# Plain fp32 matmuls for queries, keys and values in place of three fp32r passes

## What was changed

Queries, keys and values are made by plain fp32 matmuls, one for each block. ScalarE writes the weights and the turned tokens as fp32 copies to the places of the high parts (`wq_at`, `h_T`); the low parts and the subtractions of VectorE for them are gone, and so are their semaphores. A new semaphore `wq_ready` tells that a weight tile is copied, and `proj_ready` counts the tiles of `w_o` alone. The output projection, the feed-forward blocks and the products with the values keep their three passes.

```diff
--- before.py
+++ after.py
@@ -53,8 +53,6 @@
 O_UNITS = 16
 R_QKV = 0
 R_O = R_QKV + 2 * QKV_UNITS
-S_QKV = 0
-S_O = S_QKV + 24
 
 N_FFN1, N_MIX, N_FFN2, N_FINAL = 0, TT, 2 * TT, 3 * TT
 N_FFN = [N_FFN1, N_FFN2]
@@ -161,7 +159,8 @@
     x_res = at("x_res", 0, [P, TT, D])
     hT = at("hT", 32, [P, 2, 2, KD, HALF], F32R)
     w = at("w", 96, [P, 6, 2, KD * P], F32R)
-    w_k = w[:, :, :, :].rearrange("p s v (k c) -> p s v k c", k=KD)
+    wq_at = at("wq_at", 96, [P, 6, 2, KD, P])
+    h_T = at("h_T", 32, [P, 2, 2, KD, HALF])
     stage_qkv = at("stage_qkv", 144, [P, 2, KD, P])
     k_T = at("k_T", 152, [P, 2, T])
     stage_o = at("stage_o", 160, [P, 2, D])
@@ -273,6 +272,7 @@
 
         proj_hi = sem("proj_hi")
         proj_ready = sem("proj_ready")
+        wq_ready = sem("wq_ready")
         ring_full = sem("ring_full")
         ring_free = sem("ring_free")
 
@@ -292,7 +292,6 @@
         last_scaled = sem("last_scaled")
         last_finished = sem("last_finished")
         turned = sem("turned")
-        hT_hi_done = sem("hT_hi_done")
         hT_ready = sem("hT_ready")
         dve_step = sem("dve_step")
         b_o_added = sem("b_o_added")
@@ -511,7 +510,7 @@
             def load_qkv(n):
 
                 if n >= 2:
-                    sp.wait_ge(proj_ready, S_QKV + n - 1)
+                    sp.wait_ge(wq_ready, n - 1)
                 kind, i, e = QKV_TILES[n % 12]
                 dst = stage_qkv[:, n % 2]
                 if kind == "q":
@@ -523,7 +522,7 @@
             def load_wo(m):
 
                 if m >= 2:
-                    sp.wait_ge(proj_ready, S_O + m - 1)
+                    sp.wait_ge(proj_ready, m - 1)
                 _, i, dh = o_group(m // 2)
                 for s in range(2):
                     for f in range(2):
@@ -602,12 +601,6 @@
                                        stop=(last and n == len(parts) - 1 and v == 2),
                                        skip_group_check=True)
                 return mm
-
-            def columns(slot_, half, ks):
-
-                return [((w_k[:, slot_, 0, k, :], w_k[:, slot_, 1, k, :]),
-                         (hT[:, half, 0, k, :], hT[:, half, 1, k, :]))
-                        for k in ks]
 
             def turn_block(q, v):
 
@@ -761,23 +754,24 @@
                 r = R_QKV + half * QKV_UNITS + j
                 if j == 0:
                     pe.wait_ge(hT_ready, 4 * half + 4)
-                    pe.wait_ge(proj_ready, S_QKV + 12 * half + 2)
+                    pe.wait_ge(wq_ready, 12 * half + 2)
                 pe.wait_ge(ring_free, r + 1)
                 slots = slice(QKV_SLOT[0], QKV_SLOT[1] + 1, QKV_SLOT[1] - QKV_SLOT[0])
-                three_passes(banks[4 + r % RING][:, 0:KV_DIM],
-                             [((hT[:, half, 0, k, j * P:(j + 1) * P], hT[:, half, 1, k, j * P:(j + 1) * P]),
-                               (w_k[:, slots, 0, k, :], w_k[:, slots, 1, k, :]))
-                              for k in range(KD)], True, True).then_inc(ring_full, 1)
+                for k in range(KD):
+                    mm = pe.matmul(banks[4 + r % RING][:, 0:KV_DIM], h_T[:, half, 0, k, j * P:(j + 1) * P],
+                                   wq_at[:, slots, 0, k, :], start=k == 0, stop=k == KD - 1, skip_group_check=True)
+                mm.then_inc(ring_full, 1)
 
             def qk_unit(half, j, part=None):
 
                 r = R_QKV + half * QKV_UNITS + j + 2
                 if part != 1:
-                    pe.wait_ge(proj_ready, S_QKV + 12 * half + j + 1)
+                    pe.wait_ge(wq_ready, 12 * half + j + 1)
                     pe.wait_ge(ring_free, r + 1)
                 ks = range(KD) if part is None else range(4 * part, 4 * part + 4)
-                mm = three_passes(banks[4 + r % RING][:, :], columns(QKV_SLOT[j % 3], half, ks),
-                                  part != 1, part != 0)
+                for k in ks:
+                    mm = pe.matmul(banks[4 + r % RING][:, :], wq_at[:, QKV_SLOT[j % 3], 0, k, :], h_T[:, half, 0, k, :],
+                                   start=k == 0, stop=k == KD - 1, skip_group_check=True)
                 if part != 0:
                     mm.then_inc(ring_full, 1)
 
@@ -788,7 +782,7 @@
                 rows = slice(j * P, (j + 1) * P)
                 r = R_O + half * O_UNITS + n
                 if j == 0:
-                    pe.wait_ge(proj_ready, S_O + 2 * group + 2)
+                    pe.wait_ge(proj_ready, 2 * group + 2)
 
                 pe.wait_ge(o_ready, 8 * half + 4 * heads + j + 1)
                 pe.wait_ge(ring_free, r + 1)
@@ -956,7 +950,7 @@
                     if q and b < 2:
                         act.wait_ge(v_split_done, 16)
                     elif q and b == 2:
-                        act.wait_ge(proj_ready, S_O + 16)
+                        act.wait_ge(proj_ready, 16)
                     elif b == 3:
                         act.wait_ge(hn_done, N_FFN[q] + 6)
                         if q:
@@ -1137,16 +1131,16 @@
 
                 if n >= 3:
                     act.wait_ge(ring_full, qkv_done(n - 3))
-                hi_of(stage_qkv[:, n % 2], w_k[:, QKV_SLOT[n % 3], 0])
+                act.activation(wq_at[:, QKV_SLOT[n % 3], 0], stage_qkv[:, n % 2], ACT.Copy).then_inc(wq_ready, 1)
 
             def norm_back(t):
                 act.wait_ge(turned, t + 1)
                 if t == 4:
                     act.wait_ge(down_full, 28)
                 for h in range(2):
-                    act.activation(hT[:, t // 4, 0, 4 * h:4 * h + 4, (t % 4) * P:(t % 4 + 1) * P],
-                                   banks[2 * (t % 2) + h][:, :].rearrange("p (k c) -> p k c", k=4), ACT.Copy
-                                   ).then_inc(hT_hi_done, 1)
+                    ins = act.activation(h_T[:, t // 4, 0, 4 * h:4 * h + 4, (t % 4) * P:(t % 4 + 1) * P],
+                                         banks[2 * (t % 2) + h][:, :].rearrange("p (k c) -> p k c", k=4), ACT.Copy)
+                ins.then_inc(hT_ready, 1)
 
             def square_mix(t):
                 act.wait_ge(down_free, 20 + t + 1)
@@ -1735,18 +1729,6 @@
                                   ).then_inc(sink_ready, 1)
 
 
-            def lo_qkv(n):
-                lo_of(S_QKV + n, stage_qkv[:, n % 2], w_k[:, QKV_SLOT[n % 3], 0], w_k[:, QKV_SLOT[n % 3], 1])
-
-            def norm_back(t):
-                for h in range(2):
-                    dve.wait_ge(hT_hi_done, 2 * t + h + 1)
-                    rows = slice((t % 4) * P, (t % 4 + 1) * P)
-                    ins = dve.tensor_tensor(hT[:, t // 4, 1, 4 * h:4 * h + 4, rows],
-                                            banks[2 * (t % 2) + h][:, :].rearrange("p (k c) -> p k c", k=4),
-                                            hT[:, t // 4, 0, 4 * h:4 * h + 4, rows].bitcast(F32), ALU.subtract)
-                ins.then_inc(hT_ready, 1)
-
             def take_v(half, j):
                 r = R_QKV + half * QKV_UNITS + j
                 dve.wait_ge(ring_full, r + 1)
@@ -1781,31 +1763,19 @@
             down_lo_of(0, 75)
             down_lo_of(0, 76)
             norm_mix(2)
-            norm_back(0)
             norm_mix(3)
-            norm_back(1)
-            lo_qkv(0)
-            lo_qkv(1)
-            norm_back(2)
-            norm_back(3)
             for j in range(4):
                 add_down(0, 6, j)
             norm_mix(4)
             take_v(0, 0)
-            lo_qkv(2)
             norm_mix(5)
             take_v(0, 1)
             norm_mix(6)
             take_v(0, 2)
             norm_mix(7)
             take_v(0, 3)
-            lo_qkv(3)
             for n in range(2, 12):
-                if n < 6:
-                    norm_back(n + 2)
-                lo_qkv(n + 2)
                 take_qk(0, n)
-            lo_qkv(14)
 
             def maxima(u):
 
@@ -1857,7 +1827,7 @@
 
             def lo_wo(m):
                 slot_ = o_slots(m // 2)[m % 2]
-                lo_of(S_O + m, stage_o[:, m % 2, :], w[:, slot_, 0, :], w[:, slot_, 1, :])
+                lo_of(m, stage_o[:, m % 2, :], w[:, slot_, 0, :], w[:, slot_, 1, :])
 
             def add_o(half, n):
                 r = R_O + half * O_UNITS + n
@@ -1869,7 +1839,6 @@
 
             for j in range(4):
                 take_v(1, j)
-            lo_qkv(15)
             tile = 2
             for u in range(8):
                 maxima(u)
@@ -1881,8 +1850,6 @@
                 inverses(u)
                 if u >= 1:
                     take_probs(u - 1)
-                for n in SPLIT_AHEAD[u]:
-                    lo_qkv(n)
                 take_qk(1, tile)
                 tile += 1
                 if u == 7:
```

## What the kernel has to compute

```python
def rmsnorm(x, w):
    y = x * lax.rsqrt(jnp.mean(x * x, axis=-1, keepdims=True) + 1e-6)
    return y * w

def swiglu(h, w_gate, w_up, w_down):          # w_gate, w_up: 1024 x 2816
    return (jax.nn.silu(h @ w_gate) * (h @ w_up)) @ w_down

def sink_window_attention(h, w_qkv, b_qkv, sinks, w_o, b_o):
    qkv = h @ w_qkv + b_qkv                   # 1024 x 1536
    q, k, v = jnp.split(qkv, [1024, 1280], axis=-1)   # 16 heads of q, 4 of k and v, 64 wide
    # chunks of 64 tokens; each sees itself and the chunk before
    scores = jnp.einsum('bcqkgd,bcskd->bckgqs', q, kb) / 8
    probs = jax.nn.softmax(jnp.concatenate([scores, sink], axis=-1), axis=-1)[..., :-1]
    o = jnp.einsum('bckgqs,bcskd->bcqkgd', probs, vb)
    return o.reshape(bsz, seq, 1024) @ w_o + b_o

x = x + 0.5 * swiglu(rmsnorm(x, ffn1_norm), ...)
x = x + sink_window_attention(rmsnorm(x, mix_norm), ...)
x = x + 0.5 * swiglu(rmsnorm(x, ffn2_norm), ...)
out = rmsnorm(x, final_norm)
```

## The kernel as it stood

| | before |
|---|---|
| time, median of 2 runs | 1596.6 us (1596.28 to 1596.92) |
| time of the profiled execution (its span) | 1594.2 us |
| TensorE busy, matmuls | 1573.1 us (99%), 7432 instructions |
| TensorE busy, weight loads | 1310.2 us (82%) |
| VectorE busy | 1054.3 us (66%) |
| ScalarE busy | 688.0 us (43%) |
| GpSimd busy | 58.9 us (4%) |
| chain of waits | TensorE 95%, VectorE 2%, DMA 1%, ScalarE 1% |

### Profiler output for the unedited kernel

How to read it: one execution, slowest core, us unless ns; L and a number is a source line. 1 busy time by engine, 2 the same in 40 slices (tenths; PEclk the granted TensorE clock), 3 DMA queues, 4 the chain that set the end, 5 groups by cost and what they waited for, 6 DMA issues and landing times.

```text
span 1594.2 us, 21762 instructions
## 1 busy us (share of the span) xinstructions
PE 1573.1 (99%) x7432; PEld 1310.2 (82%) x7432; DVE 1054.3 (66%) x1811; ACT 688.0 (43%) x1422; POOL 58.9 (4%) x52
## 2 busy tenths in 40 slices
PE   6999999999999999999999999999999999999998
PEld 5888888888888888888888888888888888888886
DVE  7965556565468755953678777766555555497666
ACT  7433333333244444633566655433333333344454
POOL 0000000000000000050222100000000000000000
PEclk9999999999999999999999999999999999999999
DMA  5343222222485333443222422332333332874343
GB/s 175 112 138 120 99 99 99 99 99 99 152 329 186 112 95 97 126 102 83 53 55 66 161 91 80 112 119 99 99 111 115 114 111 73 299 244 137 94 133 119
DMA packets 157735, 195.59 MB, mean 123 GB/s; under 512 B 43617, under 2 KB 96993, under 8 KB 157665
## 3 DMA queue, kind: packets, MB, share of 16 engines
q1 hardware_dynamic: 157520, 194.42, 37.8%
q10 hardware_dynamic: 144, 0.26, 0.0%
HBM read 145.89 MB, written 48.76 MB: 122 GB/s over the span
## 4 chain that ended last, share of the span: by engine, by line
PE 95%; DVE 2%; DMA 1%; ACT 1%; issue 1%; SPq 0%; DVEq 0%; ACTq 0%
PE bank L601 92%; PE bank L822 1%; PE bank L836 1%; DMA stage_u<-in_ffn_w_up 1%; PE bank L631 1%; PE bank L750 0%; DVE hn L1390 0%; DVE raw L1506 0%; DMA a_raw<-hidden_forms 0%; ACT forms L939 0%; DVE slot L1454 0%; DVE forms L1427 0%; ACT x_res L945 0%; ACT slot L966 0%; DVE w L1362 0%
## 5 line engine op out<-in xcount | busy, mean ns | idle before, releaser
L601 PE MATMUL bank<-forms,slot 128*128 128x512 f32 x3744 | 852.1, 389 | 0.7 <-DVE forms L1427 0.3
L601 PEld LDWEIGHTS bank<-forms,slot 128*128 128x128 f32 x3744 | 701.8, 188 | 147.4 <-issue 1.4
L601 PE MATMUL bank<-b_ring,a_ring 128*128 128x512 f32 x1848 | 420.6, 389 | 0.1
L601 PEld LDWEIGHTS bank<-b_ring,a_ring 128*128 128x128 f32 x1848 | 346.5, 188 | 72.3 <-DVE b_ring L1558 0.5
L1002 ACT ACTIVATE buf<-bank 128x512 f32<-128x512 f32 x120 | 71.5, 598 | 333.9 <-PE bank L601 332.7
L1523 DVE TENSOR_TENSOR buf<-buf,bank 128x512 f32<-128x512 f32 x120 | 82.1, 686 | 181.9 <-PE bank L601 94.3
L1020 ACT ACTIVATE a_ring<-a_raw 128x512 fp32r<-128x512 f32 x154 | 97.0, 630 | 211.0 <-DMA a_raw<-hidden_forms 211.0
L1555 DVE TENSOR_TENSOR a_ring<-a_raw,a_ring 128x512 fp32r<-128x512 f32 x154 | 106.2, 689 | 108.8 <-ACT a_ring L1020 108.7
L601 PE MATMUL bank<-w,hT 128*128 128x512 f32 (+1 forms) x576 | 116.9, 358 | 0.6 <-DVE w L1362 0.6
L601 PE MATMUL bank<-hT,w 128*128 128x512 f32 x480 | 114.3, 394 | 0.0
L601 PEld LDWEIGHTS bank<-w,hT 128*128 128x128 f32 x576 | 93.6, 189 | 15.8 <-DVE w L1362 0.8
(11 more groups left out here) (126 smaller groups left out, 1177.8 us busy)
## 6 DMA issues: line engine op xcount, KB each, us to landing
a_raw<-hidden_forms SPq DMA_DIRECT2D x154, 256.0 KB, 2.7
hidden_forms<-buf SPq DMA_DIRECT2D x148, 256.0 KB, 2.1
stage_g<-in_ffn_w_gate SPq DMA_DIRECT2D x22, 1024.0 KB, 5.5
stage_u<-in_ffn_w_up SPq DMA_DIRECT2D x22, 1024.0 KB, 7.9
down_w<-in_ffn_w_down SPq DMA_DIRECT2D x16, 1024.0 KB, 9.0
x_res<-in_x SPq DMA_DIRECT2D x16, 512.0 KB, 8.2
stage_qkv<-in_attn_w_qkv SPq DMA_DIRECT2D x32, 256.0 KB, 3.7
stage_o<-in_attn_w_o SPq DMA_DIRECT2D x64, 128.0 KB, 2.9
```

The costliest lines, as they stand in the source:

```text
L601: mm = pe.matmul(psum, lhs, rhs, start=(first and n == 0 and v == 0), stop=(last and n == len(parts) - 1 and v == 2), skip_group_check=True)
```

## Expected

TensorE was taken to bound the kernel: 31.7 us more for queries and keys and 6.1 us for values, 37.8 us, less about 1 us of waits, gave 1633 us, range 1624 to 1641.

## On the chip

Run time went up by 2.0%.

| | before | after |
|---|---|---|
| time, median (2 runs each) | 1596.6 us | 1628.9 us (1628.57 to 1629.24) |
| ratio to before, 95% interval | | 1.0203 (1.0174 to 1.0233) |
| span of the profiled execution | 1594.2 us | 1627.3 us |
| TensorE busy, matmuls | 1573.1 us, 7432 instructions | 1604.1 us, 7208 instructions |
| VectorE busy | 1054.3 us | 1011.5 us |

The kernel became 32.3 us slower, about the 2% that the chances divide at. The interval covers both sides of that limit, but not 1. VectorE lost 42.8 us of work and TensorE gained 31.0 us of busy time.

A forecast was written before the change was run, and what follows sets the result against it.

The forecast's parts named there:

- the 2% that the chances divide at: Whole kernel: slower by over 2% got 0.73, within 2% 0.16, faster by over 2% 0.11; the limit lies at 1628.5 us.
- The bound: Projection stage: TensorE is busy for all but a fraction of a microsecond at full clock, and the waits run through its matmuls.
- The removed splitting: Residues of 24 weights and 16 activations: dropping them frees engines that hold nobody up, but for some 0.6 us.
- 1 us of waits: Whole kernel: less waiting was to take about 1 us off the added 37.8 us.
- those 0.6 us of idle: TensorE idle before the w<-hT matmuls, some 0.6 us, the one place where freed engines were said to matter.
- The term that was too large: Projection blocks: 14 or 12 ns added to each plain instruction's 427 or 213 ns, giving 882 and 450 ns a block.
- The two clocks a column: Plain projection instructions: two clocks a column each, from fp32 transposes at 109 ns for 128 columns; two instructions make four.
- The chance of 0.73 for more than 2%: Whole kernel: chance 0.73 of being slower by over 2%, a limit the sum passes only by some 5 us.
- The way to the other side: Projections: plain instructions stream a column a clock without overlap, saving 44 us, for 1552.6 us; faster by over 2% had 0.11.
- a fixed cost: Score matmuls: 68 ns an instruction at 128 and 64 columns, read as two 64-row halves overlapping under a constant price.
- VectorE's and ScalarE's slack: Projection stage: both engines were said to have time to spare, so freeing them would gain nothing but some 0.6 us.

## Review

### Why the prediction was right, and which term was too large

**The bound.** The prediction said that TensorE alone sets the time in the projection stage. This held. With only values plain the kernel took 4.6 us more, with only queries and keys plain 28.8 us more, and the starts of the matmuls give 4.6 and 28.6 us. TensorE was busy in the whole stretch from 640 to 820 us before and after.

**The main cause.** A plain fp32 block goes through TensorE as two instructions that take two clocks a column: 429.2 ns each at 512 columns, 858 ns a block, where three fp32r passes of 226.6 ns take 680 ns. Four clocks a column replace three. That costs 160 x 178.6 ns for queries and keys and 64 x 72 ns for values, 33.2 us, and the kernel took 32.3 us more. The Trainium skill ("FP8 and Floating Point Precision", "TensorE Precision Notes") states that true fp32 makes "4 passes through PE array"; the trace agrees, with 858 ns for 512 columns, 4.02 clocks a column at the granted 2.4 GHz.

**The removed splitting.** The prediction gave VectorE's freed time no value but about 1 us of waits. VectorE did lose 42.8 us of work. With the plain matmuls and all of that work kept, the kernel took 1628.79 us, and without it 1628.66 us: it was worth nothing, and not the 1 us either, since those 0.6 us of idle stand before matmuls of the output projection and were still there.

**The term that was too large.** The forecast carried what an fp32r pass of the kernel before takes over its bare columns, 14 ns, over to each plain instruction, and reckoned 882 ns a wide block (512 columns) and 450 ns a narrow one (256 columns). They took 858 and 435 ns, which is 3.8 and 1.0 us less. The old passes were a little off as well: the wide block had 680 ns and not 684, which adds 0.7 us, the narrow one 362 ns and not 354, which takes off 0.5 us. Together 37.8 us should have read 33.2. The 1 us that the forecast took off for waits was not there, and it hid a part of this error: 1633 us came out as 1628.9.

**Where it was lucky.** The two clocks a column were read from TensorE's fp32 transposes, 109 ns for 128 columns. That evidence was weaker than it seemed: with the changed kernel's wide matmuls cut to 64 and to 128 columns an instruction took 112 ns in both, so a time near 110 ns doesn't tell one clock a column from two. The conclusion was right all the same, as 256 more columns cost 211.9 ns in the changed kernel. For the same reason the 2 ns that the transposes have over 107 ns would have been a good guess at the fixed part, but no clean measure of it.

The chance of 0.73 for more than 2% leaned on the term that was too large: the measured ratio, 1.0203 with an interval of 1.0174 to 1.0233, doesn't decide which side of 2% it is on.

**The way to the other side.** It was that the attention scores' 68 ns an instruction, on 64 rows each, showed a plain instruction of one column a clock without overlap, which would have made the kernel 44 us faster. The changed kernel refutes it for the projections, with 429.2 ns for 512 columns. The 68 ns showed two halves of the array at work at once: with the two halves in turn two instructions started every 0.11 us, with one row half after the other it was one in 0.11 us, and the kernel took 9.0 us more. The forecast had read the overlap rightly, but called 68 ns a fixed cost, and that was wrong. On all 128 rows a plain matmul took 112 ns at 64 and at 128 columns, and cutting the wide matmuls of the changed kernel into eights cost 149 us.

**What the slack was.** VectorE's and ScalarE's slack beside TensorE was thinner than busy shares suggest. With one fp32r pass in place of three, which takes 88 us from TensorE, the kernel gained 32.6 us with the splits kept and 43.6 us without them. With the splits kept TensorE's idle time grew by 38 us, for weight tiles that are loaded, rounded and split one after another and for the softmax, and its busy time fell by 18 us less than the 88, which fits a lower granted clock, 0.91 on average from 640 to 830 us. The same removed splitting was worth nothing to the changed kernel and 11.1 us there. Of the versions run, those two alone were faster than both kernels, and they leave out the products with the low parts.

### What to carry to other kernels

Three fp32r passes, about three clocks a column, beat one plain fp32 matmul, about four, where TensorE is the bound and the moving operand is wide (680 against 858 ns at 512 columns, 362 against 435 ns at 256), and splitting that other engines do beside it costs nothing. Take the fixed part of an instruction from rows of its own kind: fp32 instructions had 2.5 ns over their columns where fp32r passes had 13.3 ns. Work that is removed from an engine with slack is worth nothing until the bound has moved, so ask for its price only after the step that moves the bound.

### What the runs showed of the hardware

- The 13.3 ns over the columns of an fp32r pass do not shrink with fewer weight columns: 233 ns a pass with 127 in one stretch and 227 ns in another, 230 ns with 96, against 226.6 ns with 128. The Trainium skill ("TensorE: Matmul & The Clock Gate", "Wait — 56ns, not 53.3ns?") gives a fixed 2.5 ns a matmul at full clock. The plain fp32 instructions agree (2.5 ns at 512 columns); the fp32r passes don't, and no run here shows why.
- Plain fp32 matmuls on 128 rows took 112 ns an instruction with 64 columns and with 128. On one half of the rows they started every 0.11 us, with 64 columns or with 128; issued for the two row halves in turn, two started in that time. With the start of a unit counted in that is 1.64 and 1.09 us for sixteen.
- Where TensorE had idle stretches, after passes had been taken away, its granted clock fell to 0.91 on average between 640 and 830 us; a unit of scores took up to 2.06 us there, and 1.09 us at full clock.
